# Head overlap with masks as a product, two-operation layer norms and a one-product gating bias in a hybrid decoder layer

## Chip, cores and metric

One Trainium2 chip, all 8 cores, the same program on each. A core handles two of the 16 sequences. The metric is the device time in microseconds of the slowest core.

## What is computed

A decoder layer on x (16, 2048, 1024) in float32. The reference, cut to what matters here:

```python
h = x * (1.0 + scale1) + shift1
proj = h @ w_in                                   # 1024 -> 512 q, 512 k, 512 v, 1024 gating
# attention: 4 heads, each two components of width 64, values of width 128, causal
s = where(mask, q @ k.T * 64 ** -0.5, -big)       # rotary on 16 of the 64 columns
p = softmax(s)
o = (p[0] - lam * p[1]) @ v
attn = rmsnorm(o, subln_g) * (1.0 - lam_init)
# gating: chunks of 128 positions, 4 groups of 128 columns
u, g = split(gelu(proj[..., 1536:]))
sv = einsum('gts,bnsgc->bntgc', tril(w_s), layernorm(g)) + b_s
mix = concat([attn, u * sv]) @ w_o
x = layernorm(ALPHA * x + gate1 * mix, ln1_g, ln1_b)
h2 = x * (1.0 + scale2) + shift2
x = layernorm(ALPHA * x + gate2 * ((silu(h2 @ w_gate) * (h2 @ w_up)) @ w_down), ln2_g, ln2_b)
```

## The kernel before

The program has two halves. The first, `order_a`, walks over 8 blocks of 512 tokens (`gb`, four to a sequence, `NGB` = 8); the second, `order_b`, does the FFN over the same 8 blocks. Every engine's program is written out by hand and calls `order_a` with its own functions, so the order of the calls there is the order of each engine's queue, which is executed strictly in turn. Engines meet in semaphores: `up` raises one, `at` looks up the value to wait for.

A block of the first half runs: `a1` for four token tiles (TensorE transposes x in f32, ScalarE evicts it with scale and shift into `hT`); then, woven together, `a4` of the block before (output projection L383, and on VectorE the gate product L841, the residual L846, and LayerNorm 1), `a2a` (the gating's u columns, Gelu), `a2b_mm` for each tile (q, k, v and gating products; VectorE rotates q and k, L878 to L885, and norms the gating columns, L894 to L911) and `a2b_dep` (transposes of q and k, L423; the gating product L433 with its bias L434; VectorE multiplies by u, L918). Then follows `a3`, the attention of the block. Projection groups share banks 0 to 3 in turn, transposes and gating groups banks 6 and 7, and a group waits until the one that had its bank is evicted.

LayerNorm 1 of a tile, after the statistics: VectorE adds epsilon (L855), GpSimd raises to the power -0.5 (L1076), VectorE makes -mean times the result (L858), ScalarE normalizes the tile (L618), VectorE multiplies by gamma (L861) and adds beta (L863). LayerNorm 2 in the FFN half is the same (L1027, L1129, L1030, L764, L1035, L1037). The gating's norm has no ScalarE step: L903 subtracts and scales, L906 and L911 apply gamma and beta.

Attention of a block has 4 heads in turn; a head goes over 4, 8, 12 or 16 key tiles (`nkt`). A step does the scores of the next key tile (L458, two components, banks 0 to 3 in pairs), waits for the exponents of the present one (ScalarE, L717, into `Pt`), and does the value product (L498, banks 4 and 5) and the row sums by a product with ones (L500, banks 6 and 7). The last four key tiles lie on the diagonal: only the columns from `q0` on are computed, and VectorE multiplies the 128 columns on the diagonal of `Pt` by the triangle `tri_b` (L957), for which the value product waits. Each first score of a head stands behind the last value product of the head before.

After a head, `fin1` evicts the four banks: ScalarE bank 4, and the logarithm of 6 and 7 (L683), VectorE bank 5 (L930). The next head's first value product waits for all four. `fin2`, behind the exponents of the next head's second step: ScalarE takes exp(-x) (L689), VectorE multiplies (L938) and combines the two components (L940), ScalarE squares (L692), TensorE sums the squares over partitions by an f32 product with ones into bank 2 (`squares`, L463), ScalarE takes the logarithm (L695) and exp(-x/2) (L698), and VectorE writes the head into `catT` (L944). TensorE waits for L695 (`rsum`) before the scores that use bank 2 again. For the last head of a block all this happens at the end of `a3`, ahead of the next block's `a1`.

After the last block a tail does the last output projection and four LayerNorms woven with the transposes of the FFN's first block; the FFN's first product waits for the gate product of the last tile.

## Time and profile before

| what | us |
|---|---|
| median of 3 runs | 2492.3 |
| lowest and highest | 2490.4, 2708.7 |
| the profiled execution | 2493.3 |
| its span (slowest core) | 2492.2 |
| cores' spans | 2481.9 to 2492.2 |
| PE busy | 2121.5 (85%) |
| DVE busy | 943.7 (38%) |
| ACT busy | 902.6 (36%) |

PE is TensorE, PEld its weight loads, DVE is VectorE, ACT ScalarE, POOL GpSimd and SP SyncE. The granted clock of TensorE has two levels here, 2.4 GHz (1.0) and 1.2 GHz (0.5); a mean of 0.75 is half the time at each. Busy time of PE counts the time of its instructions at whichever level they run, so a busy PE is not a PE at its full rate. A matmul's duration in a row includes its pipeline, so the distance from start to start is the time it takes from the engine. An idle time in square brackets is that of the engine before the row, with what ended it. L numbers are lines of the kernel before.

### The profile page before, as it was taken

The numbers are of one execution on the slowest core, as the hardware profiler recorded it, in microseconds if no ns is written. First come the engines' busy times: TensorE is split into PE (matmuls) and PEld (weight loads), VectorE is DVE, ScalarE is ACT, GpSimd is POOL, SyncE is SP. The second block draws the span as 40 slices with busy tenths as digits, with TensorE's granted clock in tenths as the row PEclk, the third lists the DMA queues.
The fourth block names the chain that finished last, engine by engine and source line by source line (L and its number), as shares of the span: only waits on it lengthen the run. The fifth ranks groups of instructions, "written<-read, shape, count | busy, mean of one in ns | idle before, by whom it ended". The sixth has DMA issues, their size and how long they took to land.

```text
span 2492.2 us, 28514 instructions; the slowest of 8 cores (2481.9 to 2492.2 us)
## 1 busy us (share of the span) xinstructions
PE 2121.5 (85%) x9352; PEld 923.2 (37%) x9352; DVE 943.7 (38%) x2004; ACT 902.6 (36%) x1773; POOL 103.5 (4%) x165
## 2 busy tenths in 40 slices
PE   3687977887887868778878876999999999999998
PEld 1333423423423324324234223444444444444443
DVE  0133623623511635336126115252534344343524
ACT  0335255265377253562662752121212122121211
POOL 1100000000000000000000201000000000000000
PEclk8676977888888958879888888999999999999999
DMA  9922401101101101101011917420202011111101
GB/s 159 179 34 60 111 0 43 60 1 43 60 1 34 68 1 60 43 34 69 1 43 60 137 33 134 102 93 9 93 9 93 31 71 41 61 51 51 60 26 51
DMA packets 74905, 143.96 MB, mean 58 GB/s; under 512 B 5503, under 2 KB 45313, under 8 KB 74766
## 3 DMA queue, kind: packets, MB, share of 16 engines
q1 hardware_dynamic: 30974, 104.91, 12.1%
q0 software_dynamic: 43792, 37.23, 10.8%
q8 instruction: 84, 1.38, 0.2%
q14 instruction: 55, 0.45, 0.1%
HBM read 145.79 MB, written 33.55 MB: 72 GB/s over the span
## 4 chain that ended last, share of the span: by engine, by line
PE 58%; DVE 16%; ACT 12%; issue 7%; DMA 3%; POOL 2%; DVEq 0%; ACTq 0%; POOLq 0%
PE bank L559 11%; PE bank L554 11%; PE bank L498 6%; PE bank L571 6%; PE bank L410 5%; PE bank L500 5%; PE bank L383 4%; PE bank L458 3%; ACT P L717 3%; PE bank L463 2%; PE bank L434 2%; ACT hT L612 2%; DMA w_in_sb<-w_in 2%; ACT fin L683 2%; DVE fin L938 1%
## 5 line engine op out<-in xcount | busy, mean ns | idle before, releaser
L554 PE MATMUL bank<-h2T,wg_sb 128*128 128x512 bf16 x1408 | 334.3, 380 | 8.0 <-DVE ytmp L841 6.3
L559 PE MATMUL bank<-h2T,wu_sb 128*128 128x512 bf16 x1408 | 333.7, 380 | 6.2 <-DVE gT L1000 6.2
L717 ACT ACTIVATE P<-bank 128x512 bf16<-128x512 f32 (+3 forms) x640 | 300.4, 537 | 100.8 <-PE bank L458 100.7
L498 PE MATMUL bank<-P,V 128*128 128x512 bf16 (+3 forms) x640 | 256.2, 405 | 64.0 <-ACT P L717 39.7
L571 PE MATMUL bank<-wd_sb,gT 128*128 128x512 bf16 x1408 | 308.8, 379 | 0.1
L1000 DVE TENSOR_TENSOR gT<-bank,sg 128x512 bf16<-128x512 f32 x176 | 120.9, 690 | 434.5 <-PE bank L559 434.5
L758 ACT ACTIVATE sg<-bank 128x512 f32<-128x512 f32 x176 | 104.2, 596 | 456.7 <-PE bank L554 440.0
L500 PE MATMUL bank<-P,ones_b 128*128 128x512 bf16 (+3 forms) x640 | 254.6, 403 | 0.0
L410 PE MATMUL bank<-w_in_sb,hT 128*128 128x512 bf16 x1024 | 240.1, 396 | 0.0
L554 PEld LDWEIGHTS bank<-h2T,wg_sb 128*128 128x128 bf16 x1408 | 137.4, 98 | 177.0 <-issue 13.4
L559 PEld LDWEIGHTS bank<-h2T,wu_sb 128*128 128x128 bf16 x1408 | 137.6, 98 | 175.2 <-issue 11.4
L571 PEld LDWEIGHTS bank<-wd_sb,gT 128*128 128x128 bf16 x1408 | 137.5, 98 | 160.3 <-issue 0.8
L957 DVE TENSOR_TENSOR P<-P,tri_b 128x128 bf16<-128x128 bf16 x256 | 54.5, 224 | 305.3 <-ACT P L717 304.0
L383 PE MATMUL bank<-w_o_sb,catT 128*128 128x512 bf16 x512 | 140.4, 437 | 27.1 <-DVE rtmp L881 16.2
L618 ACT ACTIVATE xbuf<-xbuf,small 128x1024 f32<-128x1024 f32 x32 | 39.7, 1240 | 316.2 <-DVE small L858 316.2
L458 PE MATMUL bank<-qT,kT 64*128 64x512 bf16 (+3 forms) x640 | 131.8, 408 | 23.4 <-ACT fin L695 23.4
L410 PEld LDWEIGHTS bank<-w_in_sb,hT 128*128 128x128 bf16 x1024 | 102.9, 101 | 130.4 <-issue 19.1
L498 PEld LDWEIGHTS bank<-P,V 128*128 128x128 bf16 x640 | 65.7, 103 | 200.3 <-issue 175.5
L463 PE MATMUL bank<-fin,ones_f 128*128 128x512 f32 x64 | 55.2, 958 | 79.6 <-ACT fin L692 79.6
L764 ACT ACTIVATE xr<-xr,smallB 128x1024 f32<-128x1024 f32 x32 | 39.7, 1240 | 176.1 <-DVE smallB L1030 176.1
L458 PEld LDWEIGHTS bank<-qT,kT 64*128 64x128 bf16 x640 | 36.0, 95 | 179.0 <-issue 174.6
L737 ACT ACTIVATE h2T<-bank,modT 128x128 bf16<-128x128 f32 x128 | 48.1, 456 | 140.0 <-PE bank L521 140.0
(118 smaller groups left out, 1998.6 us busy)
## 6 DMA issues: line engine op xcount, KB each, us to landing
xbuf<-x SPq DMA_DIRECT2D x64, 512.0 KB, 4.8
y<-xbuf SPq DMA_DIRECT2D x32, 512.0 KB, 2.6
xt<-y SPq DMA_DIRECT2D x32, 512.0 KB, 4.6
xr<-y SPq DMA_DIRECT2D x32, 512.0 KB, 3.5
y<-xr SPq DMA_DIRECT2D x32, 512.0 KB, 2.7
wg_sb<-w_gate POOLq DMA_DIRECT2D x11, 512.0 KB, 25.8
wu_sb<-w_up POOLq DMA_DIRECT2D x11, 512.0 KB, 29.0
wd_sb<-w_down POOLq DMA_DIRECT2D x11, 512.0 KB, 24.6
```

The lines of the kernel that those rows point to most:

```text
L383: mm = pe.matmul(bank[:, :], catT[:, kc, tt * 128:(tt + 1) * 128], w_o[:, kc, half * 512:(half + 1) * 512], start=(kc == 0), stop=(kc == 7))
L410: mm = pe.matmul(bank[:, :], hT[:, kc, tt * 128:(tt + 1) * 128], w_in[:, kc, col0:col0 + 512], start=(kc == 0), stop=(kc == 7))
L458: mm = pe.matmul(banks[sb0 + c][:, q0:512], kT[lo:hi, h, kt * 128:(kt + 1) * 128], qT[lo:hi, h, q0:512], start=True, stop=True)
L463: mm = pe.matmul(banks[2][:, :], ones_f[:], fin[h % 2][2][:], start=True, stop=True)
L498: pe.matmul(banks[4 + c][:, q0:512], V[:, kt, h * 128:(h + 1) * 128], pt[:, q0:512], start=(kt == 0), stop=(kt == nkt - 1))
L500: mm = pe.matmul(banks[6 + c][:, q0:512], ones_b[:], pt[:, q0:512], start=(kt == 0), stop=(kt == nkt - 1))
L554: mm = pe.matmul(banks[bg][:, :], wg[f // 2][:, kc, (f % 2) * 128:(f % 2 + 1) * 128], h2T[:, kc, :], start=(kc == 0), stop=(kc == 7))
L559: mm = pe.matmul(banks[bu][:, :], wu[f // 2][:, kc, (f % 2) * 128:(f % 2 + 1) * 128], h2T[:, kc, :], start=(kc == 0), stop=(kc == 7))
L571: mm = pe.matmul(banks[bk][:, :], gT[:, f, tt * 128:(tt + 1) * 128], wd[f // 2][:, f % 2, half * 512:(half + 1) * 512], start=(f == 0), st ...
L717: a = act.activation(out=Pt[c][pi][:, q0:512], in_=banks[pi * 2 + c][:, q0:512], func=AF.Exp, scale=0.125)
L758: a = act.activation(out=sg[f % 2][:], in_=banks[2 * (f % 2)][:, :], func=AF.Silu)
L1000: i = v.tensor_tensor(out=gT[:, f, :], in0=banks[2 * (f % 2) + 1][:, :], in1=sg[f % 2][:], op=ALU.mult)
```

## The change

Five edits. (1) `a3` issues the first scores of the next head ahead of the last value product of the present one; the evictions of the value banks go to VectorE (`fin_comb`), the square too; on ScalarE the logarithms (`fin_ln`) stand behind the next head's first exponents, exp(-x) (`fin_rl`) behind the second, and the last two steps (`fin_rms`) behind the fourth; `squares` moves behind the third value product, into bank 0. (2) The mask is added to the scores by a TensorE product of the identity with a triangle of 0 and -30000, two for each diagonal step; the VectorE masks go. (3) The last head's `squares`, `fin_rms` and `fin_cat` move behind the second `a1` of the next block. (4) Each LayerNorm becomes two fused operations, (x - mean) * gamma and then times the inverse deviation plus beta; the ScalarE step and the product of mean and deviation go. (5) The gating bias is split at setup into three bf16 parts, one for each of three partitions, and one product of 3 by 512 adds it to the whole bank.

```diff
     def order_a(on_a1, on_a4, on_a2a, on_mm, on_dep, on_a3, on_mod, on_modx, on_fin, on_tail):
             for tt in range(4):
                 on_a1(gb, tt)
+                if gb > 0 and tt == 1:
+                    on_fin(gb - 1)
...
# TensorE, a1: first transposes of a block
-                        pe.wait_ge(sem("fin_ev"), at("fin_ev", (gb - 1, 3, 3)))
+                        pe.wait_ge(sem("lnl"), at("lnl", (gb - 1, 3, 1)))
# TensorE, a2b_dep
+            pe.matmul(bank[:, :], ones_b[0:3, :], sgub3, start=True, stop=False)
             for q in range(4):
-                pe.matmul(bank[:, q * 128:(q + 1) * 128], vln[:, q * 128:(q + 1) * 128], WT[:, q, :], start=True, stop=False)
-                mm = pe.matmul(bank[:, q * 128:(q + 1) * 128], ones_f[0:1, :], sgub[0:1, q * 128:(q + 1) * 128],
-                               start=False, stop=True)
+                mm = pe.matmul(bank[:, q * 128:(q + 1) * 128], vln[:, q * 128:(q + 1) * 128], WT[:, q, :], start=False, stop=(q == 3))
+                if q == 0:
+                    mm._wait_ge(sem("vln"), at("vln", (gb, tt)))
# TensorE, scores
+                    if h > 0 and kt == 4 and c == 0:
+                        pe.wait_ge(sem("rsum"), at("rsum", (gb, h - 1)))
...
+            if kt >= 4 * (gb % 4):
+                for c in range(2):
+                    mm = pe.matmul(banks[sb0 + c][:, q0:q0 + 128], ident_b[:], tri_b[:], start=False, stop=True)
+                    up(mm, "s_mm", (gb, h, kt, c))
# TensorE, squares: bank 2 -> bank 0; a3
+            scores(gb, 0, 0)
             for h in range(4):
-                scores(gb, h, 0)
                 for kt in range(nkt):
                     if kt + 1 < nkt:
-                        if h > 0 and kt + 1 == 3:
-                            pe.wait_ge(sem("rsum"), at("rsum", (gb, h - 1)))
                         scores(gb, h, kt + 1)
+                    elif h < 3:
+                        scores(gb, h + 1, 0)
                     if kt == 0:
                         if h > 0:
-                            for i in range(4):
-                                pe.wait_ge(sem("fin_ev" if i != 1 else "fin_ev1"), ...)
+                            pe.wait_ge(sem("oev"), at("oev", (gb, h - 1, 1)))
+                            pe.wait_ge(sem("lnl"), at("lnl", (gb, h - 1, 1)))
...
-                    if kt == 1 and h > 0:
-                        pe.wait_ge(sem("Pt"), at("Pt", (gb, h, kt, 0)))
+                    if kt == 2 and h > 0:
                         squares(gb, h - 1)
# ScalarE, a3, after the exponents of step kt
-                    if kt == 1 and h > 0:
-                        fin2(gb, h - 1)
-                fin1(gb, h)
-            fin2(gb, 3)
+                    if h > 0 and kt == 0:
+                        fin_ln(gb, h - 1)
+                    if h > 0 and kt == 1:
+                        fin_rl(gb, h - 1)
+                    if h > 0 and kt == 3:
+                        fin_rms(gb, h - 1)
+            fin_ln(gb, 3)
+            fin_rl(gb, 3)
# VectorE, LayerNorm 1 (LayerNorm 2 and the gating's norm alike)
+            up(v.scalar_tensor_tensor(out=xr[:], in0=xr[:], scalar=small2[:, 12:13], in1=ln1g[:], op0=ALU.subtract, op1=ALU.mult),
+               "ln1", (gb, tt, "g"))
+            v.wait_ge(sem("ln1"), at("ln1", (gb, tt, "g")))
             v.wait_ge(sem("ln1pow"), at("ln1pow", (gb, tt)))
-            up(v.tensor_scalar(out=small2[:, 14:15], in0=small2[:, 12:13], scalar1=small2[:, 15:16], scalar2=-1.0,
-                               op0=ALU.mult, op1=ALU.mult), "ln1", (gb, tt, "nmr"))
-            v.wait_ge(sem("ln1n"), at("ln1n", (gb, tt)))
-            up(v.tensor_tensor(out=xr[:], in0=xr[:], in1=ln1g[:], op=ALU.mult), "ln1", (gb, tt, "g"))
-            v.wait_ge(sem("ln1"), at("ln1", (gb, tt, "g")))
-            up(v.tensor_tensor(out=xr[:], in0=xr[:], in1=ln1b[:], op=ALU.add), "x1", (gb, tt))
+            up(v.scalar_tensor_tensor(out=xr[:], in0=xr[:], scalar=small2[:, 15:16], in1=ln1b[:], op0=ALU.mult, op1=ALU.add),
+               "x1", (gb, tt))
# VectorE, after a head
+        def fin_comb(gb, h):
+            fs = fin[h % 2]
+            if (gb, h) != (0, 0) and (gb, h) != (0, 1):
+                v.wait_ge(sem("catatt"), at("catatt", (pgb, ph)))
+            for c in range(2):
+                i = v.tensor_copy(out=fs[c][:], in_=banks[4 + c][:, :])
+                i._wait_ge(sem("pv"), at("pv", (gb, h, nkt_of(gb) - 1, c)))
+                up(i, "oev", (gb, h, c))
+            v.wait_ge(sem("oev"), at("oev", (gb, h, 1)))
+            for c in range(2):
+                i = v.tensor_tensor(out=fs[c][:], in0=fs[c][:], in1=fs[2 + c][:], op=ALU.mult)
+                i._wait_ge(sem("rl"), at("rl", (gb, h, c)))
+                up(i, "on", (gb, h, c))
...
+            up(v.tensor_tensor(out=fs[1][:], in0=fs[0][:], in1=fs[0][:], op=ALU.mult), "sq", (gb, h))
...
         def a3(gb):
             for h in range(4):
+                fin_comb(gb, h)
+                if h < 3:
+                    fin_cat(gb, h)
```

At setup, behind the product of `WT` and ahead of the lambda operations, eight VectorE operations on 3 by 512 elements split the bias (three copies, two subtractions, three products with columns of the identity), and `tri_b` is made as (tri - 1) * 30000.

## Rows read from the trace of the kernel before

**Rows 1.** Stage table: columns us, busy (count) PE, PEld, DVE, ACT, POOL, clock, DMA.
```profile
166.90:220.80 53.90, 32.20 (x106) 10.87 (x106) 19.25 (x51) 29.56 (x64) 0.00 (x0) 0.53 0.00 1
...
1097.70:1186.80 89.10, 73.69 (x337) 37.62 (x335) 48.78 (x116) 33.76 (x68) 4.38 (x8) 0.86 0.20 71
...
1370.60:1486.80 116.20, 95.02 (x393) 28.63 (x392) 20.95 (x52) 79.79 (x159) 15.80 (x18) 0.85 0.69 82
...
1575.30:2492.20 916.90, 897.34 (x4257) 418.48 (x4255) 363.77 (x597) 178.11 (x308) 17.54 (x32) 1.00 0.15 53
```

**Rows 2.** Timeline of PE, one projection stage: start, us, what, idle before and releaser.
```profile
1108.87 4.19 PE L383 MATMUL bank<-w_o_sb,catT 128*128 128x512 bf16 x16
...
1121.39 3.61 PE L383 MATMUL bank<-w_o_sb,catT 128*128 128x512 bf16 x16 [1.42 <-ACT uT L627]
...
1134.60 3.61 PE L383 MATMUL bank<-w_o_sb,catT 128*128 128x512 bf16 x16 [2.69 <-DVE rtmp L881]
...
1144.96 0.61 PE L423 MATMUL bank<-ident_b,qk_tm 128*128 128x128 bf16 x8
1149.00 0.26 PE L433 MATMUL bank<-WT,vln 128*128 128x128 bf16 x1 [3.43 <-ACT qT L672]
...
1152.73 6.12 PE L383 MATMUL bank<-w_o_sb,catT 128*128 128x512 bf16 x16
...
1167.49 0.22 PE L433 MATMUL bank<-WT,vln 128*128 128x128 bf16 x1 [1.28 <-ACT qT L672]
...
1169.77 7.08 PE L410 MATMUL bank<-w_in_sb,hT 128*128 128x512 bf16 x32
...
1182.66 0.58 PE L423 MATMUL bank<-ident_b,qk_tm 128*128 128x128 bf16 x4 [1.75 <-DVE catT L918]
```

**Rows 3.** Timeline of ACT and of DVE, the same stage.
```profile
1099.14 11.70 ACT L612 ACTIVATE hT<-bank,modT 128x128 bf16<-128x128 f32 x32
...
1129.68 0.21 DVE L858 TENSOR_SCALAR small<-small 128x1 f32<-128x1 f32 x1 [0.73 <-POOL small L1076]
1131.27 1.22 DVE L861 TENSOR_TENSOR xbuf<-xbuf,ln1g 128x1024 f32<-128x1024 f32 x1 [1.38 <-ACT xbuf L618]
```

**Rows 4.** Grouped lines, forms apart: shapes, count, busy us, mean ns, idle before.
```profile
L434 PE MATMUL bank<-sgub,ones_f 1*128 1x128 f32 x256 | 75.9, 383 | 0.0
...
L940 DVE SCALAR_TENSOR_TENSOR fin<-fin,nlam,fin 128x512 f32<-128x512 f32 x32 | 24.0, 751 | 3.4
...
L906 DVE TENSOR_TENSOR gsv<-gsv,sglg 128x512 f32<-128x512 f32 x32 | 22.1, 692 | 3.3
```

**Rows 5.** Timeline of PE across a change of head, 16 key tiles.
```profile
758.02 0.76 PE L458 MATMUL bank<-qT,kT 64*128 64x512 bf16 x4
760.42 0.38 PE L498 MATMUL bank<-P,V 128*128 128x512 bf16 x1 [1.64 <-ACT P L717]
...
765.22 2.07 PE L463 MATMUL bank<-fin,ones_f 128*128 128x512 f32 x2 [1.64 <-ACT fin L692]
768.27 0.71 PE L458 MATMUL bank<-qT,kT 64*128 64x512 bf16 x2 [0.97 <-ACT fin L695]
769.31 0.59 PE L498 MATMUL bank<-P,V 128*128 128x512 bf16 x1 [0.33 <-ACT P L717]
```

**Rows 6.** Timeline of ACT across the same change of head.
```profile
759.65 2.09 ACT L717 ACTIVATE P<-bank 128x512 bf16<-128x512 f32 x4
761.56 1.20 ACT L689 ACTIVATE fin<-fin 128x512 f32<-128x512 f32 x2
```

**Rows 7.** Timeline of PE at the end of that attention stage.
```profile
786.53 0.22 PE L500 MATMUL bank<-P,ones_b 128*128 128x128 bf16 x1
...
793.82 1.91 PE L369 MATMUL bank<-ident_f,xbuf 128*128 128x128 f32 x8
```

**Rows 8.** Timeline of PE: first projection, and start of the FFN.
```profile
91.71 0.61 PE L399 MATMUL bank<-hT,w_in_sb 128*128 128x512 bf16 x1 [6.21 <-DMA w_in_sb<-w_in]
...
1531.14 3.57 PE L554 MATMUL bank<-h2T,wg_sb 128*128 128x512 bf16 x8 [6.34 <-DVE ytmp L841]
```

152 lines of the change are left out of this document (69 added, 83 removed).

## Prediction

> **What bounds the kernel now.** I read four views, in this order. The stage table, with boundaries at the changes between projection and attention lines [rows 1], shows two halves. The last 917 us, the FFN, run at clock 1.00 with PE busy nearly throughout; nothing there waits for what the change edits. Before it, eight attention stages and the projection stages between them run at a mean clock of 0.53 to 0.86, with PE idle for a sixth to two fifths. A granted clock of 0.85 is 70% of the time at 2.4 GHz and 30% at 1.2 GHz. Next, the timeline of PE in one projection stage [rows 2], beside DVE and ACT [rows 3]: PE stops for DVE and ACT work at the places where a LayerNorm stands ahead, in those engines' order, of the eviction that frees a bank. Third, the grouped lines [rows 4], for the bias product and two DVE prices. Fourth, PE and ACT around the change of a head [rows 5, 6] and at the end of a stage [rows 7]: after a head PE stops three times, for the evictions, for the sum-of-squares chain and for the Ln behind it. Here the clock falls too: products of 0.38 us become 0.6 us.
>
> The sum is made against the profiled execution: span 2492.2 us, time 2493.3, within 0.1% of the median shown, 2492.3.
>
> **Bias as one product.** Before, each of 32 groups has four f32 bias products of K=1, each in two passes (256 rows) [rows 4], beside its four value products. From the first value product to the next work a group takes 2.3 us at high clock (1167.49 to 1169.77) and 3.7 at low (1149.00 to 1152.73) [rows 2]. After, one bf16 product of 512 columns (0.22 us high, 0.43 low, the pitch of the L383 and L410 products) and four value products at the 0.06 to 0.08 us pitch of the 128-column transposes (eight in 0.61 us) [rows 2]: 0.45 us, at low clock 0.85. A group saves 1.85 us high and 2.9 low, all in PE's own queue; four groups a stage save 7.3 us at high clock.
>
> **LayerNorm in two operations.** Before, between the epsilon add and the gamma product a tile spends 0.73 us on POOL, 0.21 us on the nmr operation, and 1.38 us waiting for ACT: together 2.3 us [rows 3]. After, the first fused operation starts at once, the power lies behind its 1.23 us, and the second follows. The fused ones are priced at the gamma product's 1.23 us; L940, with a scalar from memory as they have, is 0.75 against the 0.69 of L906, both 512 columns [rows 4], so 1.29 is the upper end. The norm before the gating saves about 1.1 us of DVE order (0.55+0.69+0.69 and a 0.73 wait become 0.75+0.75). ACT no longer blocks: Gelu and the Q, K, V copies behind the norm's activation run as soon as their product ends.
>
> I laid out the stage from the end of the second output projection (1121.39+3.5) to the first scores (1186.83), before 61.9 us [rows 1, 2]. It is PE work at high clock, 46.1 (four QKVS groups at 6.92 us, two output projections at 3.46, four transpose sets 0.6, gating 9.1), plus idle 10.1 (2.69, 3.43, 1.75 and three of 0.9 to 1.3), plus 5.7 of low clock. After, PE work is 38.8. DVE's own order (7.1 us a tile for residual and norm, 2.0 rotary, 2.9 gating norm, 0.7 gating product) fills 51 of the 58 us from the first output projection on, and lets PE go with 5.3 us of waits: 0.35 at the rotary, 0.9 for each K, Q eviction ahead of the gating bank, 1.8 where the last K transpose waits for a gating product, 0.6 for the last eviction. That is 44.1 us, 17.8 less. The stretch before it (1108.87 on) loses its 1.42 us wait for Gelu and some low clock: 1.7. I give back 2.0 for low clock that stays (5.7 was there).
>
> **Finish of the last head moved into the next stage.** From the last product of a head to the first transpose PE spends 7.07 us [rows 7], then 11.2 us on transposes paced by 32 ACT evictions of 11.70 us in all [rows 3]: 18.3. After: Ln pair 1.08 (as two of the four P evictions), Exp pair 1.20 [rows 6], the evictions 11.70, and the last Ln and Exp (1.3) between them, 15.3 us for ACT; the output projection starts 2.0 us before the last eviction, as at 1108.87 against 1110.84: 13.3. Saved 5.0, seven times (the eighth finish goes straight to the tail). The square on DVE needs 0.69 us and ends by about 4.7 us, hidden behind these transposes; without cover it would be 0.9 on PE.
>
> So a full projection stage gives 5.0+1.7+17.8-2.0 = 22.5 us, six times: 135. The second stage has modulation products which hide the norm: 5.0 and 9 for the gating: 14. The first has no norm: 8.5 for the gating. Its eight new small DVE operations of about 0.7 us sit ahead of ACT's lambda exponent and so delay its evictions by 5.5 us; PE waits 6.21 us for the weight DMA after that point [rows 8], so this costs nothing, and 5.5 if the cover fails. In the tail DVE is the chain until PE starts the FFN at 1531.14 [rows 8]; three norms ahead of it save 2.4 each: 7. The last norm of the kernel saves 2.4. **Sum outside attention: 167 us.** Bounds: if only the gating product and the moved finish count, 35 plus 60 = 95; if all low clock in the six stages goes too, 179.
>
> **Masks as a product.** 256 products of 128 columns join PE: 0.056 us each at the pitch of the transposes, 0.107 at half that clock, so 14 to 27 us, about 0.5 us a head. DVE's 256 masks go, with the 0.16 us waits on them.
>
> **Overlapping heads.** A head of 16 key tiles takes 28.7 us (758.02 to 786.75) [rows 5, 7]. Its products at high clock are 18.9 (12 steps of six at 0.216, the pitch of L410 [rows 2], and the diagonal's 3.3), squares 0.9, idle 4.7 (after the previous head 1.6; 1.6; 0.97; 0.33; 0.16); the rest, 4.2, is low clock. After, with T the end of the last product: the next head's first exponents, whose scores now precede that product, end at T+0.74; the two Ln end at 1.82; PE, which had one score pair to do, starts its value products at 1.87 (idle 1.44). Exponents of the next tile to 2.86, two Exp to 4.06, DVE's two products, combination and square to 6.45; PE has work to 5.6, waits 0.9, does the squares to 7.5, then waits 0.8 to 0.97 for the Ln, which scores(4) needs and behind which the ready value products are queued. Idle is 3.5 with 0.2 of small waits. So three stops remain, smaller: 18.9+0.9+0.5+3.5 = 23.8 plus low clock. Low clock is between 0 and the 4.2 of now; I take it in proportion to idle, 3.1: 26.9, a saving of 1.8 us. For four key tiles ACT's and DVE's chain sets a cycle of 9.4 us at high clock and 11.2 at low; such a stage, 53.9 us less 7.1 of its end, is nearly all at low clock [rows 1]: 46.8 us for four heads. A first head has no predecessor to finish and takes about 8 (products 3.3 at high clock, 6.6 at low, and 1.4 to wait), so the others take 12.9. 12.9 less 11.2 is 1.7, about the same. 24 following heads by 1.8 are 43; eight first heads lose 0.5 for masks: **39 us**. Bounds: 0.7 less a head if the low clock stays (13 us), 4.9 if it goes (114).
>
> Total 167+39 = 206, so 2493.3-206 = **2287 us**.
>
> **Rivals.** *A port between DVE and POOL.* The power now runs while DVE does the first fused operation, where it used to run with DVE waiting (0.73 us) [rows 3]. If POOL can't read while DVE reads two operands, the power's 0.55 us plus 0.1 of signals come after each 1.23 us operation instead of behind it: 1.3 us a tile with the gating norm, of which I put half on PE's path: 28 tiles x 0.65 = 18 us, 2305. No row of before has the two together. The Trainium skill, "SBUF — State Buffer", the rules on the shared port pair, says that a DVE instruction with two SBUF inputs and a GpSimd instruction that reads SBUF exclude each other, the later one waiting for the whole of the earlier; by that rule this case holds. Chance 0.2.
>
> *The head overlap moves its waits.* The Ln pair is behind two more exponents, scores(4) waits for the Ln, and masks lengthen PE: if the low clock grows by the 1.1 us that the idle time gives, plus masks, attention gives 0: 2326. For it: all three stops remain in program order. Against: each is shorter. Chance 0.17.
>
> *The clock stays up in attention.* Then 3.1 us a head more are saved, 24 x 3.1 = 74: 2213. For it: a third of attention time is at low level and each fall follows stops. Against: 3.5 us idle within 9. Chance 0.1.
>
> *Slower.* Short products and stops keep PE at 1.2 GHz throughout attention. Its products are 353 us at high clock (3.3, 8.4, 13.6 and 18.8 us a head, four heads, twice), so 706, with squares 60, masks 27 and 24 us of stops 817 us, against 615 now (the eight stages, first and last in [rows 1], add up to 672; less 7.1 each): +202-167 = +35, 2528. It decides from 782 us of attention on. Against: a run of six full steps brings the clock up before. Chance 0.02.
>
> *Nothing from the norms,* because other work binds PE: 95+39 less, 2359. Against: the waits named in [rows 2]. Chance 0.06.
>
> **How the numbers follow.** The forecast has 0.45 (2255 to 2320). The two cases of 2305 and 2326 lie in the range; it reaches from 2225, leaving out most of the high-clock case, to 2350, leaving out the last two: [2225, 2350] holds 8 in 10. A measurement of this kernel can tell about 2% (2442 to 2542) from no change: faster 0.96, within 0.02, slower 0.02.
>
> **What would show it.** Gating: groups of five products in 0.45 to 0.9 us. Norms: no ACT row of 1024 columns, and DVE's wait before the second fused operation zero (right) or about 0.6 us (port). Projection stages near 74 us counted from the last product of the head. Attention: heads of 16 tiles near 27 us with three PE waits, for Ln, the square on DVE, and the Ln of the root; the mean clock above 0.85. FFN unchanged at 917 us. It is wrong if projection stages stay above 80 us, or a head above 28.5.

## Result, and the profile after

The changed kernel takes 2225.1 us (median of four runs) against 2491.3 of the kernel before beside it: a ratio of 0.893, interval 0.891 to 0.895. The forecast was 2287, the range 2225 to 2350; the time lies on its lower edge, inside by less than 0.1 us. In one of the four runs the cores of one die showed a lower granted clock and the time was 2455 us; the ratios and intervals of this document leave such runs out, of both kernels. The first part of the page of the profiled execution, busy time and share of the span:

```profile
span 2223.9 us, 27690 instructions; the slowest of 8 cores (2210.7 to 2223.9 us)
PE 1947.1 (88%) x9214; PEld 869.0 (39%) x9384; DVE 907.6 (41%) x1724; ACT 802.0 (36%) x1645; POOL 180.0 (8%) x165
```

PE is busy for 174 us less, although it has 256 mask products more: its products run at the higher clock more often. POOL is the surprise. It has the same 96 small powers as before, and yet its busy time has grown from 103.5 to 180.0 us.

For the split by stages I take an attention stage from its first scores to its last row-sum product, and a projection stage from there to the next first scores, both from the timeline of PE:

| part | before | after | gain | forecast |
|---|---|---|---|---|
| eight attention stages | 614.9 | 520.5 | 94.5 | 39 |
| first projection stage | 166.9 | 155.4 | 11.5 | 8.5 |
| second | 117.2 | 103.3 | 13.9 | 14 |
| six full ones | 580.4 | 448.9 | 131.5 | 135 |
| tail, to the first FFN product | 51.7 | 47.2 | 4.4 | 7 |
| FFN without its last norm | | | 10.6 | 0 |
| last norm | | | 2.0 | 2.4 |

Together 268.3 us (the last norm and the FFN share the 12.6 us by which the stretch from the first FFN product to the end is shorter). All but one of the parts outside attention came within a few us; attention gave almost two and a half times its forecast, and the FFN was not unchanged.

**A projection stage.** The timeline of PE in the stage that [rows 2] show, now from 1056.3 to 1130.9 (start, us, engine, line, what, idle before and its releaser):

```profile
1057.60 1.07 PE L372 MATMUL bank<-ident_f,xbuf 128*128 128x128 f32 x8 [1.10 <-ACT fin L690]
...
1068.93 5.09 PE L386 MATMUL bank<-w_o_sb,catT 128*128 128x512 bf16 x15
...
1084.21 7.07 PE L413 MATMUL bank<-w_in_sb,hT 128*128 128x512 bf16 x32
1092.09 3.61 PE L386 MATMUL bank<-w_o_sb,catT 128*128 128x512 bf16 x15 [0.81 <-DVE rtmp L910]
...
1103.88 0.37 PE L435 MATMUL bank<-sgub,ones_b 3*128 3x512 bf16 x1 [0.82 <-ACT qT L680]
1104.18 0.40 PE L437 MATMUL bank<-WT,vln 128*128 128x128 bf16 x4
...
1129.70 0.38 PE L426 MATMUL bank<-ident_b,qk_tm 128*128 128x128 bf16 x4 [2.54 <-DVE catT L946]
...
1130.87 1.04 PE L465 MATMUL bank<-qT,kT 64*128 64x512 bf16 x4
```

The last row sum of the stage before starts at 1056.29. Of the 7.07 us before the first transpose [rows 7] 1.3 are left; the output projection starts 12.6 us after that row sum (forecast 13.3). From 1084.21 to the first scores PE takes 46.7 us (forecast 46.1, with 2.0 of low clock). The waits in it are 6.9 us where I had 5.3, above all the last, 2.54 for the gating product instead of 1.8; in exchange the long products all have their high-clock length (32 in 7.07 us), so the 2.0 us kept for low clock were not needed. A gating group is 0.37 + 0.40 us.

**POOL beside VectorE.** Timelines of DVE and of POOL at one norm of the tail:

```profile
1247.51 0.15 DVE L884 TENSOR_SCALAR small<-small 128x1 f32<-128x1 f32 x1
1247.58 1.28 DVE L887 SCALAR_TENSOR_TENSOR xbuf<-xbuf,small,ln1g 128x1024 f32<-128x1024 f32 x1
1249.38 1.28 DVE L891 SCALAR_TENSOR_TENSOR xbuf<-xbuf,small,ln1b 128x1024 f32<-128x1024 f32 x1 [0.53 <-POOL small L1100]
```
```profile
1247.75 1.53 POOL L1100 TENSOR_TENSOR small<-small,mhalf 128x1 f32<-128x1 f32 x1 [6.75 <-DVE small L884]
```

The power took 0.55 us with DVE waiting for it (mean of 32: 548 ns). Now it is issued inside the first fused operation, lasts 1.53 us, and ends 0.42 us after that operation does. DVE waits 0.53 us. The port rival's mechanism is there.

**A head of 16 key tiles.** PE across the same change of head as in [rows 5], and the end of that stage, which answers [rows 7]:

```profile
644.50 0.39 PE L465 MATMUL bank<-qT,kT 64*128 64x512 bf16 x2
646.91 0.38 PE L509 MATMUL bank<-P,ones_b 128*128 128x512 bf16 x1 [2.02 <-ACT P L725]
...
650.86 1.13 PE L476 MATMUL bank<-fin,ones_f 128*128 128x512 f32 x2 [0.56 <-DVE fin L970]
652.86 0.50 PE L465 MATMUL bank<-qT,kT 64*128 64x512 bf16 x2 [0.87 <-ACT fin L703]
653.29 0.39 PE L507 MATMUL bank<-P,V 128*128 128x512 bf16 x1
...
663.62 0.28 PE L472 MATMUL bank<-tri_b,ident_b 128*128 128x128 bf16 x2
...
668.21 0.22 PE L509 MATMUL bank<-P,ones_b 128*128 128x128 bf16 x1
669.53 1.07 PE L372 MATMUL bank<-ident_f,xbuf 128*128 128x128 f32 x8 [1.10 <-ACT fin L690]
```

Three stops of 2.02, 0.56 and 0.87 us: 3.45 in all, forecast 3.5. Behind them the value product has 0.39 us, where [rows 5] have 0.59: in this head the clock did not fall. In the two heads before it, it did. The same view by head, from the end of one head to the end of the next (columns as in [rows 1]), for the second and the third change of head of this stage:

```profile
619.46:644.35 24.89, 21.67 (x107) 7.57 (x107) 4.78 (x7) 19.18 (x39) 0.00 (x0) 0.93 0.00 1
644.35:668.21 23.86, 20.25 (x105) 7.19 (x105) 4.78 (x7) 19.00 (x38) 0.00 (x0) 1.00 0.00 1
```

A mean clock of 0.93 over 24.9 us is some 3.5 us at the low level; before the change the three heads in this place have 0.82 over about 28.8 us, some 10 us. ScalarE in this place has the order that the diff writes:

```profile
644.27 1.09 ACT L725 ACTIVATE P<-bank 128x512 bf16<-128x512 f32 x2 [0.37 <-PE bank L465]
645.24 1.09 ACT L690 ACTIVATE fin<-bank 128x512 f32<-128x512 f32 x2
646.20 1.12 ACT L725 ACTIVATE P<-bank 128x512 bf16<-128x512 f32 x2
647.15 1.19 ACT L697 ACTIVATE fin<-fin 128x512 f32<-128x512 f32 x2
```

The stage table with boundaries at the first scores and the last row sum (us, busy of PE, PEld, DVE, ACT, POOL, clock, DMA share, GB/s), for before and then for after, the stages of 4 and of 16 key tiles:

```profile
166.90:213.70 46.80, 30.28 (x103) 10.08 (x102) 16.52 (x47) 26.32 (x58) 0.00 (x0) 0.54 0.00 1
...
678.40:786.80 108.40, 93.93 (x391) 28.50 (x390) 18.22 (x48) 76.54 (x152) 0.00 (x0) 0.84 0.00 1
```
```profile
155.40:189.40 34.00, 23.79 (x133) 10.05 (x134) 13.48 (x20) 22.56 (x51) 0.00 (x0) 0.82 0.13 21
...
572.30:668.40 96.10, 85.14 (x415) 29.39 (x422) 15.12 (x23) 74.40 (x148) 0.00 (x0) 0.94 0.00 1
```

Half of the cycles are lost at low clock, so one minus the mean clock, times the length of a stage, is what low clock can cost it at most. Over the eight stages (clock before 0.54, 0.75, 0.85, 0.84, 0.58, 0.80, 0.87, 0.86; after 0.82, 0.92, 0.92, 0.94, 0.77, 0.89, 0.94, 0.91) that is 127 us before and 49 after. So up to 78 of the 94.5 us are clock. The six full projection stages have a mean clock of 0.83 to 0.87 before and of 0.92 to 0.97 after; the same working gives 87 us before and 24 after, so up to 63 of their 131.5 us are clock too.

**The FFN.** The waits of PE in it before (waited for, us in total, times, longest); in the kernel after this view has no row left:

```profile
PE bank L559 <- DVE gT L1000: 6.2, 7, 0.9
PE bank L554 <- ACT sg L758: 1.2, 3, 0.6
```

At each new block PE used to wait for the product of gate and up branch on DVE and for the Silu on ACT. In both engines' order a norm chain of the block before stood ahead of them, and the chain is now shorter on one and gone from the other.

### The profile page after: what moved, and what is told of

It is laid out like the page before. It is cut to its first block, busy times and chain, and to the rows that moved or that the text cites. A ratio compares the mean times of both kernels' runs of the same rounds, so it can differ in the third digit from the quotient of the medians.

```text
span 2223.9 us, 27690 instructions; the slowest of 8 cores (2210.7 to 2223.9 us)
## 1 busy us (share of the span) xinstructions
PE 1947.1 (88%) x9214; PEld 869.0 (39%) x9384; DVE 907.6 (41%) x1724; ACT 802.0 (36%) x1645; POOL 180.0 (8%) x165
## 3 DMA queue, kind: packets, MB, share of 16 engines
q1 hardware_dynamic: 30978, 104.91, 13.3%
## 4 chain that ended last, share of the span: by engine, by line
PE 73%; DVE 8%; ACT 7%; issue 5%; DMA 4%; POOL 3%; DVEq 0%; ACTq 0%; SPq 0%; POOLq 0%
PE bank L565 14%; PE bank L570 14%; PE bank L582 14%; PE bank L507 6%; PE bank L509 6%; PE bank L413 4%; PE bank L465 4%; PE bank L386 3%; PE bank L402 3%; ACT hT L623 2%; DMA w_in_sb<-w_in 2%; DMA kT<-ada_w 2%; ACT fin L690 2%; PE bank L476 1%; POOL small L1100 1%
## 5 line engine op out<-in xcount | busy, mean ns | idle before, releaser
L509 PE MATMUL bank<-P,ones_b 128*128 128x512 bf16 (+3 forms) x640 | 233.7, 373 | 42.7 <-ACT P L725 41.2
L507 PE MATMUL bank<-P,V 128*128 128x512 bf16 (+2 forms) x600 | 217.6, 371 | 14.0 <-ACT fin L690 12.3
L413 PE MATMUL bank<-w_in_sb,hT 128*128 128x512 bf16 x1012 | 224.0, 379 | 5.2 <-DVE rtmp L910 4.8
L958 DVE COPY fin<-bank 128x512 f32<-128x512 f32 x64 | 41.2, 685 | 293.8 <-PE bank L509 293.8
L465 PE MATMUL bank<-qT,kT 64*128 64x512 bf16 (+3 forms) x640 | 125.3, 383 | 19.1 <-ACT fin L703 19.1
L386 PE MATMUL bank<-w_o_sb,catT 128*128 128x512 bf16 x484 | 120.9, 401 | 11.4 <-DVE rtmp L910 4.8
L1153 POOL TENSOR_TENSOR smallB<-smallB,mhalf 128x1 f32<-128x1 f32 x32 | 48.7, 1521 | 876.7 <-DVE smallB L1052 876.7
L1100 POOL TENSOR_TENSOR small<-small,mhalf 128x1 f32<-128x1 f32 x32 | 48.6, 1520 | 734.0 <-DVE small L884 734.0
L646 ACT ACTIVATE qk_tm<-bank 128x384 bf16<-128x384 f32 x64 | 31.4, 490 | 183.5 <-PE bank L413 183.5
L372 PE MATMUL bank<-ident_f,xbuf 128*128 128x128 f32 x256 | 50.3, 342 | 51.4 <-ACT hT L623 40.8
```

The source lines that it names most:

```text
L386: mm = pe.matmul(bank[:, :], catT[:, kc, tt * 128:(tt + 1) * 128], w_o[:, kc, half * 512:(half + 1) * 512], start=(kc == 0), stop=(kc == 7))
L413: mm = pe.matmul(bank[:, :], hT[:, kc, tt * 128:(tt + 1) * 128], w_in[:, kc, col0:col0 + 512], start=(kc == 0), stop=(kc == 7))
L465: mm = pe.matmul(banks[sb0 + c][:, q0:512], kT[lo:hi, h, kt * 128:(kt + 1) * 128], qT[lo:hi, h, q0:512], start=True, stop=(kt < 4 * (gb % 4)))
L507: pe.matmul(banks[4 + c][:, q0:512], V[:, kt, h * 128:(h + 1) * 128], pt[:, q0:512], start=(kt == 0), stop=(kt == nkt - 1))
L509: mm = pe.matmul(banks[6 + c][:, q0:512], ones_b[:], pt[:, q0:512], start=(kt == 0), stop=(kt == nkt - 1))
L1100: i = pool.tensor_tensor(out=small2[:, 15:16], in0=small2[:, 14:15], in1=mhalf[:], op=ALU.pow)
```

## The experiments

All times are medians; a ratio is against the kernel before, timed on the same chip. Differences between two experiments are differences of ratios times 2492.

### Outside attention: each part alone

**Only the one-product bias** on the kernel before.

```diff
+            pe.matmul(bank[:, :], ones_b[0:3, :], sgub3, start=True, stop=False)
             for q in range(4):
-                pe.matmul(bank[:, q * 128:(q + 1) * 128], vln..., WT[:, q, :], start=True, stop=False)
-                mm = pe.matmul(bank[:, q * 128:(q + 1) * 128], ones_f[0:1, :], sgub[0:1, ...], start=False, stop=True)
+                mm = pe.matmul(bank[:, q * 128:(q + 1) * 128], vln..., WT[:, q, :], start=False, stop=(q == 3))
```

> The kernel before with the gating bias as one bf16 product alone. My sum: 1.85 us a group at high clock, 2.9 at low, 32 groups, 59 to 93 us of PE's own queue, less where a wait takes its place (the eviction of K ahead of the gating bank, 0.9 us a group, is there already): about 60 us faster, ratio 0.976. Rival: the projection stages are held by VectorE's order through the layer norms, and the time saved on PE turns into waits for it: under 30 us.

Measured: 2453.3 us, ratio 0.985 (0.983 to 0.987), 39 us. The six full stages give 32.3 (5.4 each), the first 8.9. Alone, less of the shorter group is seen: PE still waits for evictions that stand behind a norm, in the stage of [rows 2] 3.33 and 2.25 us ahead of the first two groups, where those rows have 3.43 and 1.28. So the first wait stayed and the second took up part of what the shorter group gave.

**Only the norms in two operations** on the kernel before (all three norms, as in the diff of the change).

> The kernel before with all three layer norms in two VectorE operations and no ScalarE step. My sum, after the trace of the changed kernel: power on GpSimd 1.52 us, a VectorE wait of 0.5 us a tile, 1.8 us less a tile of DVE's order: projection stages 5 to 8 us shorter each by the waits for Gelu, rotary and evictions (40 to 50 us), the FFN 10 us, the tail 4, the end 2: 55 to 65 us faster, ratio 0.975. Rival: without the shorter gating group the norms bind nothing on PE and only FFN, tail and end change: 15 us.

Measured: 2418.3 us, ratio 0.971 (0.969 to 0.972), 74 us. The six full stages give 54.0 (9.0 each), the tail 4.4, and the stretch from the first FFN product to the end goes from 961.1 to 947.8 us: 13.3. With only the bias changed it stays at 961.0 and its waits for gT remain. So the FFN's gain belongs to the norm.

**The last head's finish back at the end of the stage,** in the kernel after.

```diff
             for tt in range(4):
                 on_a1(gb, tt)
-                if gb > 0 and tt == 1:
-                    on_fin(gb - 1)
...
             on_a3(gb)
-        on_fin(NGB - 1)
+            on_fin(gb)
```

> The changed kernel with the sum of squares, root and catT product of a stage's last head back at the end of the stage instead of behind the second transposes of the next block. The prediction's 5.0 us a stage, seven stages: 35 us slower. Exp(-x) stays ahead of the evictions in both, so the part that can return is the stop for the square and for the root, 4.5+2.0 less what ScalarE's evictions would have filled: between 20 and 40 us slower. Rival: the transposes are paced by ScalarE anyway and nothing is lost: under 8 us.

Measured: 2260.4 us, ratio 0.907 (0.905 to 0.909), 34 us slower than the change. The full stages take 79 to 81.5 us instead of 74 to 76: 30.9 in six, 5.2 each, against 5.0 in the forecast. The three parts by themselves make 32.3 + 54.0 + 30.9 = 117 of the 131.5 us. This kernel has the shorter norm and the shorter group together and still gives 100.6 us in the six stages, where the two alone make 86.3: so the other 14 us appear when edits stand together, by this most likely these two, though the attention edits are in this kernel too and no run has the two by themselves.

The forecast's number is met here, but not by what it was made of. The mean clock of the six stages is 0.89 to 0.91 instead of 0.92 to 0.97, so of the 30.9 us up to 25 are clock, and the 5.0 of the forecast was laid out without a term for it.

### In attention: what of it works

**Masks back on VectorE,** **no overlap of heads,** and **both,** each in the kernel after. The mask edit restores the triangle of ones, VectorE's product and the value product's wait for it. The overlap edit:

```diff
-            scores(gb, 0, 0)
             for h in range(4):
+                scores(gb, h, 0)
                 for kt in range(nkt):
                     if kt + 1 < nkt:
                         scores(gb, h, kt + 1)
-                    elif h < 3:
-                        scores(gb, h + 1, 0)
# ScalarE
             for h in range(4):
+                if h > 0:
+                    fin_ln(gb, h - 1)
...
-                    if h > 0 and kt == 0:
-                        fin_ln(gb, h - 1)
```

> The changed kernel with the masks back on VectorE as a product of P with the triangle, 256 operations of 0.22 us, and no mask product on PE. If the mask product on PE is only a price for the shorter chain (0.5 us a head, 14 us in all, against waits of 0.2 to 0.3 us at a diagonal step): within 10 us of the changed kernel. If the attention gain rests on masks leaving VectorE: slower by more than 25 us, with PE waiting for P from VectorE at the first steps of short heads.

> The changed kernel with the first scores of a head behind the last value product of the one before and the two logarithms ahead of the exponents, as before; everything else of the change stays. If the order of scores is what made the attention stages 94 us shorter: slower by 40 us or more. If it is the rest (the square on VectorE, squares behind the third step, fewer waits so that the clock stays up): under 20 us slower, about 0.5 us of idle at each of 24 head changes.

> The changed kernel with both the masks back on VectorE and the scores and logarithms back in the order of before. Each alone was 6 to 8 us faster than the changed kernel. If they add: 2210, ratio 0.887. If masks on VectorE hurt more once PE's order is the old one (the product waits for P): no better than either, 2216 or above.

Measured: masks on VectorE 2218.5 us, ratio 0.890 (0.888 to 0.892); no overlap 2217.3, 0.890 (0.888 to 0.891); both undone 2220.3, 0.891 (0.889 to 0.892). Attention takes 519.9, 516.5 and 519.0 us, the change 520.5. The overlap and the masks give nothing; without either or both the kernel is 7 to 9 us faster, with intervals that meet. With the overlap PE has nothing to do between the early scores and the end of the logarithms, and the first stop of a head of 16 key tiles is 2.02 us. Without it PE stops for 1.02 us there and for 0.28 one step later; the stops of a head add up to about 3 us in either.

**Only the finish spread over later steps,** on the kernel before, its order of heads, masks, norms, bias and ScalarE's square left as they were.

```diff
-                    if kt == 1 and h > 0:
-                        pe.wait_ge(sem("Pt"), at("Pt", (gb, h, kt, 0)))
+                    if kt == 2 and h > 0:
                         squares(gb, h - 1)          # bank 0 instead of 2
# scores: the wait for rsum moves from kt 3 to kt 4
# ScalarE, after the exponents of step kt
                     if kt == 1 and h > 0:
                         fin2(gb, h - 1)
+                    if kt == 2 and h > 0:
+                        fin_sq(gb, h - 1)
+                    if kt == 3 and h > 0:
+                        fin_rms(gb, h - 1)
```

> The kernel before with one edit: the finish of a head is spread over the next head's steps (square behind its third exponents, sum of squares behind its third value product and in bank 0, root behind its fourth exponents, product into catT behind that). ScalarE still squares and evicts one value bank, VectorE still masks, the norms are as before. Theory: PE's stops after a head were long because all of the finish stood between two steps, and the spread is what gave the attention stages 94 us: 50 us or more faster, attention stages near 550 us from 615. Rival: the work taken off ScalarE (square and one eviction, 1.1 us a head) gave it: under 20 us.

Measured: 2405.7 us, ratio 0.966 (0.964 to 0.967). Attention falls from 614.9 to 528.7 us, that is 86 of the change's 94.5, and nothing else moves (projection 860.7 against 864.5). The stops of PE in a change of head there:

```profile
718.59 0.58 PE L497 MATMUL bank<-P,V 128*128 128x512 bf16 x1 [1.76 <-ACT P L721]
...
723.56 1.02 PE L465 MATMUL bank<-fin,ones_f 128*128 128x512 f32 x2
725.45 0.50 PE L460 MATMUL bank<-qT,kT 64*128 64x512 bf16 x2 [0.87 <-ACT fin L699]
```

The stop ahead of the squares is gone: PE has one more step of products (one more key tile) while the chain runs. In the eight attention stages PE's idle time falls from 125.6 to 80.1 us and its busy time, with the same products, from 489.3 to 448.7: about half of the 86 us is waiting, the other half is clock. This part of edit (1) is the cause of the gain. The later step, the other bank and the later wait for `rsum` moved together, and no run parts them.

**The other way round: finish early** in the kernel without overlap: `squares` behind the second value product in bank 2, root and exponent behind the second exponents.

```diff
+                        if h > 0 and kt + 1 == 3:
+                            pe.wait_ge(sem("rsum"), at("rsum", (gb, h - 1)))
                         scores(gb, h, kt + 1)
...
-                    if kt == 2 and h > 0:
+                    if kt == 1 and h > 0:
                         squares(gb, h - 1)
# ScalarE
-                    if h > 0 and kt == 3:
+                    if h > 0 and kt == 1:
                         fin_rms(gb, h - 1)
```

> The kernel of no_head_overlap with the finish drawn together again: squares behind the second step in bank 2, logarithm and root behind the second exponents, scores of the fourth tile waiting for the logarithm. VectorE still squares and evicts both value banks. If the spread is the cause: 40 us or more slower than no_head_overlap. If the move of work to VectorE is: under 15 us slower.

Measured: 2297.4 us, ratio 0.922 (0.920 to 0.924), 81 us slower than with the finish spread; attention 600.7 against 516.5, projection the same (701.8, 702.7). With this all but 14 us of the gain of attention is gone, though masks, copies and square are those of the change. PE in a change of head:

```profile
679.02 0.38 PE L504 MATMUL bank<-P,V 128*128 128x512 bf16 x1 [0.90 <-ACT P L724]
...
683.86 1.53 PE L473 MATMUL bank<-fin,ones_f 128*128 128x512 f32 x2 [2.49 <-DVE fin L967]
686.36 0.71 PE L462 MATMUL bank<-qT,kT 64*128 64x512 bf16 x2 [0.98 <-ACT fin L700]
687.41 0.59 PE L504 MATMUL bank<-P,V 128*128 128x512 bf16 x1 [0.34 <-ACT P L724]
```

Stops of 4.7 us as before the change, 0.59 us products behind them, and a mean clock of 0.87 in that stage where the kernel with the finish spread has 0.97.

### The clock

**A longer chain:** no overlap, and two more 512-column products on VectorE ahead of the square.

```diff
+            for n in range(2):
+                up(v.tensor_tensor(out=fs[1][:], in0=fs[0][:], in1=fs[0][:], op=ALU.mult), "pad", (gb, h, n))
+                v.wait_ge(sem("pad"), at("pad", (gb, h, n)))
             up(v.tensor_tensor(out=fs[1][:], in0=fs[0][:], in1=fs[0][:], op=ALU.mult), "sq", (gb, h))
```

> The kernel of no_head_overlap with two more VectorE operations of 512 columns (0.69 us each and their handover, 1.6 us) ahead of the square of each head: the stop for the square grows from 0.56 to about 2.2 us, as long as in the kernel before. If the low clock after a head comes in at a certain density of stops: more than the stops themselves (24 x 1.6 = 38 us) is lost, 60 us or more, and the attention clock falls toward 0.84. If the time is the stops' alone: 30 to 40 us slower, the clock as it was.

Measured: 2291.2 us, ratio 0.919 (0.918 to 0.921), 74 us more than without the two operations. PE's waits for the square (waited for, us, times, longest), with the two and without:

```profile
PE bank L476 <- DVE fin L971: 61.1, 29, 6.1
```
```profile
PE bank L476 <- DVE fin L968: 21.9, 21, 4.5
```

So 39 us of stops were added, and 71.6 us of attention (588.1 against 516.5). The other 32 us are low clock. The head in which most of it lies:

```profile
682.06 2.08 PE L476 MATMUL bank<-fin,ones_f 128*128 128x512 f32 x2 [2.39 <-DVE fin L971]
685.01 0.71 PE L465 MATMUL bank<-qT,kT 64*128 64x512 bf16 x2 [0.87 <-ACT fin L701]
...
690.77 0.63 PE L507 MATMUL bank<-P,ones_b 128*128 128x512 bf16 x1
...
691.49 0.38 PE L507 MATMUL bank<-P,ones_b 128*128 128x512 bf16 x1
```

From 682 to 691 us the products have low-clock length, about 9 us at half speed after a stop of 2.39 us. This is the long case: the two heads before it, with a stop of 2.40 us, have a mean clock of 0.94 over 27.15 us, some 3.5 us at the low level. Without the two operations all three heads have 1.00.

**Later still:** no overlap, `squares` ahead of the fourth step's value products, in bank 2, the wait for its logarithm ahead of the scores of the sixth key tile.

```diff
+                    if kt == 3 and h > 0:
+                        for c in range(2):
+                            pe.wait_ge(sem("Pt"), at("Pt", (gb, h, kt, c)))
+                        squares(gb, h - 1)
...
-                    if kt == 2 and h > 0:
-                        squares(gb, h - 1)
# scores
-                    if h > 0 and kt == 4 and c == 0:
+                    if h > 0 and kt == 5 and c == 0:
                         pe.wait_ge(sem("rsum"), at("rsum", (gb, h - 1)))
```

> The kernel of no_head_overlap with the sum of squares one step later and ahead of that step's value products (fourth tile, bank 2), so that the four value products lie between it and the scores that wait for its logarithm. The two stops that remained, 0.56 for the square and 0.87 for the logarithm, should both go: 24 x 1.4 = 34 us at most, of which short heads keep half; 15 to 34 us faster than no_head_overlap. Rival: ScalarE becomes what paces the steps behind the logarithm and the exponents are late by the same time: within 8 us.

Measured: 2199.8 us, ratio 0.883 (0.882 to 0.884). It beats both kernels, the change by 26 us. Attention takes 502.4 us. The stops in a change of head are 2.6 us, none over 1.2. The two that were to go are smaller, 0.48 for 0.80 and 0.65 for 0.87:

```profile
634.35 0.38 PE L511 MATMUL bank<-P,ones_b 128*128 128x512 bf16 x1 [1.20 <-ACT P L726]
...
637.09 0.38 PE L509 MATMUL bank<-P,V 128*128 128x512 bf16 x1 [0.29 <-ACT P L726]
...
638.97 1.12 PE L476 MATMUL bank<-fin,ones_f 128*128 128x512 f32 x2 [0.48 <-DVE fin L969]
...
642.11 0.38 PE L509 MATMUL bank<-P,V 128*128 128x512 bf16 x1 [0.65 <-ACT P L726]
```

**Filling the stops with work,** on the kernel before: the scores of the second and third key tile of each following head are computed three times.

```diff
-                mm = pe.matmul(banks[sb0 + c][:, q0:512], kT[...], qT[...], start=True, stop=True)
+                for _ in range(3 if h > 0 and kt in (1, 2) else 1):
+                    mm = pe.matmul(banks[sb0 + c][:, q0:512], kT[...], qT[...], start=True, stop=True)
```

> The kernel before with the score products of the second and third key tile of each head but the first issued three times each into the same bank, 8 more products of 512 columns a head, 24 heads, so 41 us more of PE work at high clock, put into the stops after a head. If half the loss at a head change is the clock that falls after the stops (4.2 us a head of 16 tiles): attention clock 0.9 or more and 20 to 60 us faster though PE does more. If the clock is not set by those stops: unchanged or slower by up to 40 us, same clock.

Measured: 2492.1 us, ratio 0.999 (0.998 to 1.000), attention 612.2 us, clock 0.891 to 0.897 against 0.878 to 0.885. The scores stand ahead of exponents on the same chain, so the extra products made the chain later: the stops still are 0.16 + 1.22 + 2.32 + 0.98 + 0.34 = 5.0 us in a change of head. But 24 x 8 products more, 41 us at high clock, cost no time there, and what low clock can cost in attention fell from 127 to 98 us. So with stops of about the same length the engine was at its high level for longer; whether the extra work between the stops did this or their new places, this run does not tell.

**Stops and clock, kernel by kernel.** The heads of 16 key tiles with a head ahead of them are the cleanest case: six on a core, 48 on the eight cores of a profiled execution. For each kernel the largest single stop of a head, all its idle time, and its time at the low level:

| kernel | largest stop, us | idle, us | at low level, us |
|---|---|---|---|
| no overlap | 0.9 to 1.3 | 2.9 to 3.4 | 0 in all 48 |
| both undone | 0.9 to 1.1 | 3.0 to 3.5 | 0 in all 48 |
| later still | 0.9 to 1.2 | 2.3 to 2.8 | 0 in all 48 |
| spread alone | 1.7 to 1.8 | 2.7 to 4.2 | some 3.5 in 34, 0 in 14 |
| masks on VectorE | 1.7 to 1.8 | 2.6 to 3.2 | some 3.5 in all 48 |
| the change | 1.8 to 2.2 | 2.7 to 3.6 | some 3.5 in 34, 0 in 14 |
| finish at the end | 1.8 to 2.2 | 2.7 to 3.6 | some 3.5 in 30, 0 in 18 |
| power first | 1.8 to 2.2 | 2.7 to 3.6 | some 3.5 in 16, 0 in 32 |
| filling | 2.0 to 2.3 | 4.5 to 5.3 | some 7 in 44, 3.5 in 4 |
| before | 1.6 to 2.4 | 4.3 to 5.9 | some 10 in 36, 7 in 12 |
| longer chain | 2.4 | 4.5 to 5.0 | some 3.5 in 37, 7 or 10 in 11 |
| finish early | 2.5 | 4.6 to 5.2 | some 3.5 in 10, 7 in 35, 10 in 3 |

One head of both undone, the stop ahead of its first value product and then its row by head, and the row of the head of spread alone whose stop of 1.76 us is shown above:

```profile
621.55 0.38 PE L502 MATMUL bank<-P,V 128*128 128x512 bf16 x1 [1.05 <-ACT P L722]
```
```profile
619.70:643.50 23.80, 20.54 (x99) 6.78 (x99) 6.52 (x15) 18.97 (x38) 0.00 (x0) 1.00 0.00 1
```
```profile
716.00:740.60 24.60, 21.81 (x102) 7.17 (x100) 5.23 (x13) 20.20 (x40) 0.00 (x0) 0.93 0.00 1
```

A fall shortens the stops behind it, since products take longer: in the change the idle time is 3.2 to 3.6 us in the heads without a fall and 2.7 to 3.2 in those with one. So heads without a fall are to be compared: 3.2 to 3.6 us in the change, whose other 34 heads fell, and 3.0 to 3.5 with both edits undone, where none did. The sums are nearly alike; the largest stop is 1.8 us or more in the one and 1.1 or less in the other. The last four kernels differ from the rest in the sum. The change, the finish at the end and the power first have the same program in attention and differ in how many heads fell, so no length of a single stop is a rule, and no run varied the largest stop with the sum held.

### The power

**DVE waits for the power ahead of the first fused operation,** in the kernel after, in all three norms.

```diff
+            v.wait_ge(sem("ln1pow"), at("ln1pow", (gb, tt)))
             up(v.scalar_tensor_tensor(out=xr[:], in0=xr[:], scalar=small2[:, 12:13], in1=ln1g[:], ...
             v.wait_ge(sem("ln1"), at("ln1", (gb, tt, "g")))
-            v.wait_ge(sem("ln1pow"), at("ln1pow", (gb, tt)))
```

> The changed kernel with one wait moved: VectorE waits for GpSimd's power ahead of the first fused operation instead of ahead of the second. If the two engines exclude each other while VectorE reads two operands: the power is back at 0.55 us from 1.52, the wait is 0.73 us where it was 0.51, and the time is within 5 us of the changed kernel, since hiding the power was worth almost nothing. If the 1.52 us has another cause: it stays, and the tile takes 1.5 us more: 20 us or more slower.

Measured: 2243.4 us, ratio 0.901 (0.899 to 0.902), 18 us slower than the change. POOL by lines (busy us, mean ns, idle before), in this kernel and then in the kernel after:

```profile
L1100 POOL TENSOR_TENSOR small<-small,mhalf 128x1 f32<-128x1 f32 x32 | 17.6, 549 | 756.6 <-DVE small L884 756.6
L1105 POOL TENSOR_TENSOR small<-small,mhalf 128x1 f32<-128x1 f32 x32 | 17.5, 548 | 238.2 <-DVE small L929 238.2
```
```profile
L1100 POOL TENSOR_TENSOR small<-small,mhalf 128x1 f32<-128x1 f32 x32 | 48.6, 1520 | 734.0 <-DVE small L884 734.0
L1105 POOL TENSOR_TENSOR small<-small,mhalf 128x1 f32<-128x1 f32 x32 | 31.6, 986 | 202.3 <-DVE small L929 202.3
```

The same instruction is at 548 ns again as soon as DVE stands still beside it. In the change it takes 1520 beside an operation of 1024 columns (1.28 us) and 986 beside one of 512 (0.74 us). DVE's waits at the two norms of a tile, in all: 1.09 us in the change, (16.4 + 18.4) / 32, and 1.76 us here, (24.2 + 3.3 + 23.4 + 5.4) / 32. These 0.67 us a tile, times 28 tiles, are 19 us, and the projection stages grew by 16.7: a DVE delay goes into the stage at nearly full price. Not all of that is waiting: in the six full stages, 15.4 us longer, the mean clock is 0.91 to 0.95 instead of 0.92 to 0.97, which can be up to 10 us of it.

## Why the prediction came out as it did

**The reading of the projection stages held in their sum.** PE stopped for DVE and ACT work behind a norm, and the six full stages gave 131.5 us for 135, the second 13.9 for 14, the first 11.5 for 8.5. By parts the full stage was foreseen as 5.0 for the finish (5.2 measured), 7.3 for the bias groups at high clock (5.4 alone), and the rest for the norms (9.0 alone, 2.4 more together). What the sum does not show is the clock: it had 3.7 us less of low clock a stage in the part that was laid out, 22 in six, and up to 63 came. Some of that stands where waits or ScalarE's evictions set the time, so the measured sum doesn't say how much of it was gained; that it came within 3% is in part luck.

**The port rival was true as a mechanism, and the forecast held in spite of it.** I gave it 0.2. Its wait is 0.51 us for a LayerNorm and 0.58 for the gating's norm, 1.09 us a tile where I had 1.3. But half of that on PE's path was too little: the power-first run puts some 0.9 of a DVE delay into the stage, clock included. The same traces say where it was covered: PE waits 1.6 us more in that stretch than laid out, and the 2.0 us kept for low clock did not come. Two errors of opposite sign, so the 131.5 is not a proof of each term. The Trainium skill, "SBUF — State Buffer", section "SBUF: two separate sides", has the shared pair of ports as an exclusive lock, on which the other engine blocks for the whole instruction. The traces agree: 1520 and 986 ns against 548, by the length of DVE's operation.

**Attention is the step that failed, and in it one term.** It read: "Low clock is between 0 and the 4.2 of now; I take it in proportion to idle, 3.1." The stops themselves were right (3.45 us for 3.5, three of them, with the first longer and the second shorter than laid out), and so was the floor of 23.8 us: the six following heads of 16 key tiles on this core take 23.9 to 24.9 us. Low clock thus costs 0.1 to 1.1 us in them, not 3.1. In the small stages I had it as "nearly all at low clock"; a following head of four key tiles takes 8.8 us on the mean (7.5 to 9.5) where I had 11.2 and had named 9.4 for high clock. In sum the clock term was taken as 24 x 1.1 = 26 us, and up to 78 were gained: that is up to 52 of the 55.5 us that attention was off, and the heads of 16, 24.6 us on the mean for 26.9, say the same (24 x 2.3 = 55). Taking the loss in proportion to the idle time was the error. In the heads of 16 idle fell by a third, from 4.9 to 3.2 us, and the time at the low level from some 9 to some 3 us; in the longer chain 1.6 us more of stops brought 1.3 us more of low clock.

**The rival for attention** ("the clock stays up", 0.1) gave 2213 and is what happened in the main; of its price, 3.1 us a head of 16, 2.3 came, since in 34 of 48 such heads the clock still fell for some 3.5 us. I had argued against it with the total, 3.5 us idle within 9. The table by kernels suggests that the total alone does not decide: 3.0 to 3.5 us in stops of 1.1 at most never brought a fall, and about the same with one stop of 1.8 to 2.2 often did. Where between these the limit lies, no run settles.

**The cause within the edit was not the one named.** I priced "overlapping heads" as one thing. The overlap and the masks together are worth nothing (0.891 without both, 0.893 with). The gain is in the lines that move `squares` one step later and into another bank, with its wait, and ScalarE's last two operations behind the fourth exponents. Moving `squares` and the wait for its Ln, "behind which the ready value products are queued", one step further gave another 17 us.

**FFN "unchanged at 917 us" was wrong** by 10.6 us. I read clock 1.00 and PE busy "nearly throughout" in [rows 1], and did not ask for PE's waits there. Those are 7.4 us in ten places, each at a block's start, behind the norm in DVE's and ACT's order; the other 3 us I have not traced. For the **tail** I had 7 us of which 4.4 came; the three norms on its chain carry the port's wait, 3 x 0.53 us, which is 1.6 of the missing 2.6.

The whole: 2287, less 55.5 for attention and 10.6 for the FFN, plus 3.5 (full stages) and 2.6 (tail), less 3.0 (first stage), is 2224; the profiled execution is 2225.

## What to carry to other kernels

Where a row shows products at low clock behind a cluster of stops, work out the new time once with the stretch at low clock as it is and once without it, and give each its chance, rather than take a share in proportion to the idle time. Look at the largest stop as well as at the sum: one stop of 1.7 to 2.2 us often brought low clock where several of up to 1.3 us, as long in sum, brought none. In a chain that crosses engines, look first for how many steps of independent work stand between the link that is awaited and the wait, since one step more (here one key tile) was worth more than all the early issue. And ask for the waits also in the half that is called full: under 1 us a block, at the same place in each, is a queue order.

## What the runs showed of the hardware

A power of 128 x 1 on POOL takes 548 ns when DVE is idle or waiting, 986 ns beside a fused DVE operation of 512 columns, and 1520 ns beside one of 1024, and ends 0.42 us after it. Starting it together with the long operation still pays against waiting for it (1.09 us a tile against 1.76), but behind the long operation there are still 0.42 us of its 0.55 to wait for.

Two VectorE products of 0.69 us on a chain between the heads cost 24 x 3.0 us rather than 24 x 1.6: nearly half is the clock. In heads of 16 key tiles it was at its low level for some 3.5 to 10 us with a largest stop of 2.4 us, for 3.5 us or not at all with one of 1.7 to 2.2, and never in 144 heads with none over 1.3 us. A bias of 3 x 512 in bf16 takes 0.30 us from start to start at high clock, where four f32 products of K=1 beside their value products made a group of 2.3 us.
